# The third sequence's norm begun inside the last round of the second sequence's heads

## Chip, cores and metric

The kernel runs on the 8 cores of one Trainium2 chip. 24 sequences of 2048 tokens by 1024 channels are divided three to a core; the cores exchange nothing. The metric is device microseconds of the slowest core.

## What is computed

The reference is one layer of a hybrid encoder, applied to every sequence:

```python
h = _rms_norm(x, norm_mix)
q, k, v, g, u = jnp.split(h @ w_in, [512, 1024, 1536, 2048], axis=-1)
ret = _retention(q, k, v, g, gn_gain)      # 4 heads of 128, rotary, both directions, head norm, silu(g) gate
ssm = _s5(u, ...)                          # 32 groups of 16 channels, complex scan, both directions, gelu, GLU
x = x + jnp.concatenate([ret, ssm], -1) @ w_out
h = _rms_norm(x, norm_ffn)
x = x + _conv_ffn(h, w_up, conv_w, conv_b, w_down)   # 2816 wide, depthwise conv of width 3, gated gelu
y = _rms_norm(x, norm_final)
```

Only the first two lines, and the last head of the retention, are touched by the change. The norm of a token needs the mean square of its 1024 channels; `v` is one product of the normed `h` with a 1024x512 matrix.

## The kernel before

**Stages.** For each of its three sequences in turn, s = 0, 1, 2, a core does the norm with the values (`*_norm`), the S5 input u (`*_u`) and the heads (`*_heads`). After the third sequence's heads it goes through the three sequences again for the S5 output, the output projection and the FFN. Each engine has its own program in a fixed order written by hand (`pe_...`, `act_...`, `dve_...`, `pool_...`, and `sp_...` for the DMA queue of SyncE); an instruction that waits for a semaphore holds up all that stands behind it on its engine.

**The norm** works on 16 tiles of 128 tokens. For tile i: SyncE loads 512 KB of x into one of four buffers (`load_xt`, L490); ScalarE squares and sums it (`act_sq`, L965); GpSimd makes 1/sqrt of it in two tiny steps (`rstd`, L795, L797); VectorE scales x into a bf16 tile, one of two `hbs` (`dve_hb`, L1469); TensorE transposes it in 8 pieces (`norm_transpose`, L1823) into PSUM bank 0 or 1; ScalarE (even tiles, L975) or VectorE (odd ones, L1481) copies it into `hT`; TensorE multiplies by the value weights `wv` (8 matmuls of 512 columns, L1842) into bank 2 or 3; ScalarE (even, L979) or VectorE (odd, L1484) copies that into `V`. Buffer i mod 4 is loaded again once `dve_hb` of tile i is done. In the norm of s = 1 each tile also has 8 transposes that build S5 tables (`pe_sums`, L1815, with their copies L957 and L1504).

**The heads** are five rounds hh = 0 to 4 of 20 steps n. Round hh projects and rotates head hh and does the retention of head hh - 1, so the last round, hh = 4, has no projection: only retention of head 3. In it GpSimd finishes the rotation of head 3 (L842 to L848: eight items, twelve products and sums), TensorE turns the keys (L1968), ScalarE scales them (L1076); in steps 2 to 9 the chunk states (TensorE L1980, VectorE L1607/L1610, ScalarE L1081) and the scores (TensorE L1990, VectorE L1617) go on together; in steps 10 to 17 the outputs (TensorE L2008 to L2014). For each of four blocks of 512 tokens there follow: a square (ScalarE L1087), a mean over channels by matmul (L2027), Ln and Exp (ScalarE L1099, L1101), the scaled output (VectorE L1626) and the gate product (GpSimd L823). After the fourth SyncE stores the 2 MB of gated outputs (`store_mixr`, L629).

**Filling work of VectorE.** In the heads of s = 0 VectorE builds S5 tables between its other work (`dve_sums`, 41 products or sums of 128x1024, L1433), dealt out by `sum_ops`. In everything from the u of s = 1 to the heads of s = 2 it runs the first sequence's S5 scan (`scan_next`, L1655 to L1663), 116 instructions dealt out by `scan_ops` and by the loops of norm and u; the instructions 28 to 87 are tiny (128x64), the last 28 are large (128x960).

**The hand-over now.** In the last round of s = 0 and s = 1 two tiles of the next norm are squared and scaled; all transposes and values come after the round, behind step 19. SyncE loads tile 4 and all later ones after it has issued `store_mixr`. For s = 0 the tiles 1 to 3 also have to wait until `dve_sums` is done, since they share memory.

Of the kernel before, what the change touches and what calls it, by code (L numbers as in the profile page):

```python
# [8 lines left out]
F32 = mybir.dt.float32  # L9
# [34 lines left out]
def scan_ops(s, hh, n):  # L44
    if s == 1:
# [6 lines left out]
        return (1 if hh == 3 else 2) if n >= 10 else 0  # L52
# [28 lines left out]
CARRY_AT = {2: 6, 3: 8, 4: 8, 5: 6, 9: 7, 10: 7, 11: 7, 12: 7}  # L81

# [70 lines left out]
def emit(nc, counts):  # L153
# [42 lines left out]
    with contextlib.ExitStack() as st:  # L196
# [263 lines left out]
        def mean_bank(h, b4):  # L460
            return 3 if h == 3 and b4 % 2 else 4
# [30 lines left out]
        def load_nmix(sync, s):  # L492
            sync.dma_start(out=nmixb, in_=nmix_d.partition_broadcast(128)).then_inc(*l_nm(s))

        def load_wv(sync, s):
            if s == 1:
                sync.wait_ge(*cv_v[0])
            sync.dma_start(out=wv, in_=wI_unit(UNIT_V, 512)).then_inc(*l_wv(s))
# [6 lines left out]
        def sp_norm(sync, s):  # L505
# [7 lines left out]
            for i in range(NX, 16):  # L513
# [67 lines left out]
        def sp_heads(sync, s):  # L581
# [27 lines left out]
            if s < NSEQ - 1:  # L609
# [6 lines left out]
                load_wv(sync, s + 1)  # L616
# [151 lines left out]
        def pool_norm(gpsimd, s):  # L768
            for i in range(0 if s == 0 else AHEAD, 16):
# [35 lines left out]
        def pool_heads(gpsimd, s):  # L805
            for hh in range(5):
                for n in range(20):
# [83 lines left out]
        def act_program(scalar):  # L891
# [6 lines left out]
            for i in range(2):  # L898
                scalar.wait_ge(*l_wvf[0])
                scalar.activation(out=wv[:, i * 4:i * 4 + 4, :], in_=wvf[:, i * 4:i * 4 + 4, :], func=AF.Copy).then_inc(*c_act("wv", i))  # L900
# [65 lines left out]

        def act_norm(scalar, s):
            decays = act_decays(scalar)
            for i in range(19):
                if AHEAD <= i < 16:  # L970
                    act_sq(scalar, s, i)
                if 2 <= i < 18 and (s == 0 or i % 2 == 0):
                    t = i - 2
                    scalar.wait_ge(*p_tr[s, t])
                    scalar.activation(out=hT[:, :, t * 128:(t + 1) * 128], in_=pbb(t % 2).rearrange("p (k t) -> p k t", k=8), func=AF.Copy).then_inc(*a_hT(s, t))  # L975
                if i >= 3 and i % 2 == 1:
                    t = i - 3
# [1270 lines left out]
```

## Time and profile before

| what | value |
|---|---|
| runs shown, median (lowest to highest) | 2651.45 us (2650.01 to 2805.24) |
| profiled execution | 2648.06 us |
| its span, slowest core (core 2) | 2646.5 us |
| spans of all cores | 2636.4 to 2646.5 us |
| TensorE busy | 2380.0 us, 90% |
| VectorE / ScalarE / GpSimd busy | 68% / 48% / 34% |

The profile is of one execution. Its own time stands 1.6 us above the span of its slowest core and 3.4 us below the median of the runs. All rows further down are of core 2. Where the profile names PE, DVE, ACT, POOL and SP it means TensorE, VectorE, ScalarE, GpSimd and SyncE; PEclk is the granted TensorE clock as a share of full speed. In a timeline, the bracket behind a row gives the idle time of the engine before it and who ended it. Matmuls overlap, so in a timeline the distance from one start to the next tells more than a row's own duration.

### The profile page before, as it was taken

What the parts mean: (1) busy time and instruction counts of PE and PEld (TensorE: products, weight loads), DVE (VectorE), ACT (ScalarE), POOL (GpSimd) and SP (SyncE); (2) the same over time, 40 slices, a digit from 0 to 9 for tenths busy, and PEclk for the clock granted to TensorE, in tenths of its full rate; (3) what the DMA queues carried; (4) which work ended last, traced back from release to release, by engine and by line L of the source; (5) the groups of instructions that cost most, each with busy time, mean ns of one, the idle gap of its engine ahead of it and who ended that gap; (6) DMA issues with size and microseconds to landing.
All of it is one profiled execution on the core that took longest, in us unless ns stands there. A gap on an engine that the chain in (4) does not pass through costs nothing.

```text
span 2646.5 us, 39539 instructions; the slowest of 8 cores (2636.4 to 2646.5 us)
## 1 busy us (share of the span) xinstructions
PE 2380.0 (90%) x12744; PEld 1183.6 (45%) x12744; DVE 1804.9 (68%) x2371; ACT 1270.0 (48%) x1931; POOL 896.4 (34%) x962
## 2 busy tenths in 40 slices
PE   3798769876898699999999999999999999999998
PEld 1444336433554354444444544444444544444443
DVE  7667766777777545886797456976896356745752
ACT  4555554465446655551454355542552545533541
POOL 4207641476236521331232122331331113312330
PEclk9899979998999799999999999999999999999999
DMA  9822046686647384522423774414216765223212
GB/s 207 135 103 68 33 144 163 155 113 97 195 153 99 124 262 172 199 71 89 159 69 136 241 249 157 153 68 163 103 50 215 229 217 183 80 80 112 72 49 96
DMA packets 122375, 361.31 MB, mean 137 GB/s; under 512 B 22640, under 2 KB 52976, under 8 KB 107632
## 3 DMA queue, kind: packets, MB, share of 16 engines
q1 hardware_dynamic: 84336, 333.62, 37.5%
q0 software_dynamic: 37840, 25.17, 8.6%
q8 instruction: 109, 1.79, 0.3%
q14 instruction: 90, 0.74, 0.1%
HBM read 299.53 MB, written 112.71 MB: 156 GB/s over the span
## 4 chain that ended last, share of the span: by engine, by line
PE 74%; DVE 10%; issue 6%; ACT 5%; DMA 4%; POOL 1%; DVEq 0%; SPq 0%; ACTq 0%; POOLq 0%
PE ph L2152 31%; PE ph L2137 17%; PE ph L2102 6%; PE ph L1952 5%; PE ph L1873 3%; PE ph L1842 2%; PE ph L2085 1%; DVE big L1433 1%; DMA big<-x 1%; ACT big L1076 1%; DVE big L1598 1%; DMA big<-wU_s 1%; PE ph L1913 1%; DVE big L1626 1%; DVE big L1617 1%
## 5 line engine op out<-in xcount | busy, mean ns | idle before, releaser
L2152 PE MATMUL ph<-big 128*128 128x512 bf16 x4224 | 919.4, 381 | 15.9 <-DMA big<-wU_s 10.4
L2152 PEld LDWEIGHTS ph<-big 128*128 128x128 bf16 x4224 | 414.2, 98 | 520.0 <-issue 26.7
L2137 PE MATMUL ph<-big 128*128 128x512 bf16 x2112 | 457.0, 379 | 0.2 <-POOL big L884 0.2
L1749 DVE SCALAR_TENSOR_TENSOR big<-ph,big 128x1023 f32<-128x1023 f32 x264 | 338.1, 1281 | 143.2 <-ACT big L1196 85.3
L2137 PEld LDWEIGHTS ph<-big 128*128 128x128 bf16 x2112 | 206.6, 98 | 249.6 <-issue 0.9
L1952 PE MATMUL ph<-big 128*128 128x512 bf16 x1152 | 279.3, 389 | 20.7 <-DVE big L1598 18.3
L875 POOL TENSOR_TENSOR big<-big 128x1023 bf16<-128x1023 f32 x66 | 155.8, 2361 | 338.9 <-ACT big L1171 338.9
L795 POOL TENSOR_SCALAR big<-big 128x1 f32<-128x1 f32 x144 | 53.2, 370 | 624.3 <-ACT big L1178 376.3
L842 POOL TENSOR_TENSOR big<-big 128x512 bf16<-128x512 f32 x96 | 138.8, 1447 | 316.8 <-DVE big L1598 316.6
L1178 ACT ACTIVATE big<-big 128x1024 bf16<-128x1024 f32 x48 | 50.7, 1057 | 351.9 <-DVE big L1732 351.9
L1598 DVE TENSOR_TENSOR big<-ph,big 128x512 f32<-128x512 f32 x192 | 128.5, 683 | 81.8 <-ACT big L1057 66.4
L1732 DVE TENSOR_TENSOR big<-ph,big 128x512 f32<-128x512 f32 x96 | 61.8, 686 | 172.9 <-PE ph L2137 172.9
L1756 DVE SCALAR_TENSOR_TENSOR big<-ph,big 128x1024 f32<-128x1024 f32 x132 | 169.4, 1283 | 13.8
L1753 DVE SCALAR_TENSOR_TENSOR big<-ph,big 128x1023 f32<-128x1023 f32 x132 | 169.3, 1283 | 13.8
L1952 PEld LDWEIGHTS ph<-big 128*128 128x128 bf16 x1152 | 112.0, 100 | 146.5 <-issue 38.9
L2102 PE MATMUL ph<-big 128*128 128x512 bf16 x768 | 172.6, 379 | 3.6 <-DVE big L1686 3.6
L1196 ACT ACTIVATE big<-ph,big 128x1024 f32<-128x1024 f32 x132 | 157.8, 1196 | 0.0
L1202 ACT ACTIVATE big<-ph,big 128x1023 f32<-128x1023 f32 x132 | 157.8, 1196 | 0.0
L1195 ACT ACTIVATE big<-ph,big 128x1 f32<-128x1 f32 x132 | 46.4, 351 | 215.4 <-PE ph L2152 215.4
L1171 ACT ACTIVATE big<-big 128x1023 f32<-128x1023 f32 (+1 forms) x132 | 138.9, 1053 | 19.0 <-DVE big L1756 19.0
L884 POOL TENSOR_TENSOR big<-big 128x896 bf16<-128x896 f32 x66 | 137.6, 2085 | 0.0
L1842 PE MATMUL ph<-big 128*128 128x512 bf16 x384 | 104.9, 423 | 19.0 <-ACT big L975 19.0
(181 smaller groups left out, 3364.0 us busy)
## 6 DMA issues: line engine op xcount, KB each, us to landing
big<-wU_s SPq DMA_DIRECT2D x66, 1024.0 KB, 4.9
big<-x SPq DMA_DIRECT2D x96, 512.0 KB, 6.2
x_s<-big SPq DMA_DIRECT2D x48, 512.0 KB, 3.5
big<-x_s SPq DMA_DIRECT2D x48, 512.0 KB, 3.4
y<-big SPq DMA_DIRECT2D x48, 512.0 KB, 2.6
big<-wD_s SPq DMA_DIRECT2D x3, 5632.0 KB, 25.5
big<-s5far_s SPq DMA_DIRECT2D x6, 2048.0 KB, 10.9
big<-sx_s SPq DMA_DIRECT2D x6, 2048.0 KB, 9.9
```

The costliest lines, as they stand in the source:

```text
L875: gpsimd.tensor_tensor(out=aT[:, c, 0:HALF - 1], in0=A_[:, 1, 0:HALF - 1], in1=A_[:, 0, 0:HALF - 1], op=ALU.mult).then_inc(*g_cp(s, u))
L1196: scalar.activation(out=acc[u % 2][:, vg, 0:HALF], in_=z, func=AF.Identity, scale=cw[:, ch, 1:2], bias=cb[:, ch:ch + 1]).then_inc(*a_z(s, ...
L1202: scalar.activation(out=acc[u % 2][:, vg, 2:HALF + 1], in_=z[:, 1:HALF], func=AF.Identity, scale=cw[:, ch, 1:2], bias=cb[:, ch:ch + 1]).th ...
L1598: vector.tensor_tensor(out=dst, in0=pbf(PART[part, h, pi] % 4), in1=table[:, tb * 512:(tb + 1) * 512], op=ALU.mult).then_inc(*v_r(part, s, ...
L1749: vector.scalar_tensor_tensor(out=A_[:, vg, p + 1:p + 1 + n], in0=z[:, 0:n], scalar=cw[:, ch, 0:1], in1=A_[:, vg, p + 1:p + 1 + n], op0=AL ...
L1753: vector.scalar_tensor_tensor(out=A_[:, vg, 0:n], in0=z[:, 1:HALF], scalar=cw[:, ch, 2:3], in1=A_[:, vg, 0:n], op0=ALU.mult, op1=ALU.add). ...
L1756: vector.scalar_tensor_tensor(out=A_[:, vg, 0:HALF], in0=z, scalar=cw[:, ch, 2:3], in1=A_[:, vg, 0:HALF], op0=ALU.mult, op1=ALU.add).then_ ...
L1842: inst = tensor.matmul(pbf(2 + t % 2), lhsT=hT[:, kt, t * 128:(t + 1) * 128], rhs=wv[:, kt, :], start=kt == 0, stop=kt == 7)
L1952: inst = tensor.matmul(pbf(m % 4), lhsT=w, rhs=hT[:, kt, tb * 512:(tb + 1) * 512], start=kt == 0, stop=kt == 7)
L2102: inst = tensor.matmul(pbf(b * 2 + hf), lhsT=mixT[:, kt, i * 128:(i + 1) * 128], rhs=wo[:, kt, hf * 512:(hf + 1) * 512], start=kt == 0, st ...
L2137: inst = tensor.matmul(pbf(down_bank(i) + hf), lhsT=lhsT, rhs=wdn[:, c, hf * 512:(hf + 1) * 512], start=c == 0, stop=c == NCT - 1)
L2152: inst = tensor.matmul(ph[u % 2 * 2 + vg][:, hf * 512:(hf + 1) * 512], lhsT=wup[n % NWU][:, kt, vg, (c % 2) * 128:(c % 2 + 1) * 128], rhs= ...
```

## The change

Three things move, at both hand-overs (s = 0 to 1 and s = 1 to 2).

1. **More of the next norm inside round hh = 4.** New tables give the step n at which tiles are squared (`SQ_AT`), scaled (`HB_AT`), transposed (`TR_AT`) and multiplied (`VAL_AT`). For s = 2: squares of tiles 0 to 9 at steps 9 to 18, scaling of 0 to 8 at steps 10 to 18, transposes of 0 to 7 at steps 12 to 19, values of 0, 1, 2 at steps 15, 17, 19. For s = 1: squares of 0, 1, 2 at steps 6, 16, 18, scaling of 0 and 1 at 9 and 18, transposes and values of tile 0 alone at 11 and 19. The loops of the norm then start at `PRE` (1 and 8) and use `VAL_IN` and `SUM_IN`; the S5 table transposes of s = 1 come one tile later than before.
2. **Filling work moved from the end of round 4 to its beginning.** `scan_ops` for s = 1: four instructions at each of the steps 0 and 1 where two stood at each of the steps 10 to 19; the norm of s = 2 takes 36 in place of 21. `sum_ops` for s = 0: two at steps 0, 1, 9, 10 and 11 in place of one at each of 10 to 19.
3. **Buffers, banks, loads.** For s > 0 the scaled tiles and the norm's gain lie in the space of the projection weights, and `wv` in that of the scaled keys, so the gain is loaded earlier and `wv` later (after the last state). Tiles up to 5 (s = 1) and 12 (s = 2) are loaded before `store_mixr`. The mean of the fourth block goes to bank 7 in place of 3, which frees bank 3 for values.

```diff
 def scan_ops(s, hh, n):          # s == 1
-        return (1 if hh == 3 else 2) if n >= 10 else 0
+        if hh == 4:
+            return 4 if n < 2 else 0
+        return 1 if n >= 10 else 0
 def sum_ops(hh, n):
-    return 1 if n >= (10 if hh == 4 else 11) else 0
+    if hh == 4:
+        return 2 if n < 2 or 9 <= n < 12 else 0
+    return 1 if n >= 11 else 0
+PRE = {1: 1, 2: 8}
+SQ_AT = {1: {6: (0,), 16: (1,), 18: (2,)}, 2: {9: (0,), 10: (1,), ..., 18: (9,)}}
+HB_AT = {1: {9: (0,), 18: (1,)}, 2: {10: (0,), 11: (1,), ..., 18: (8,)}}
+TR_AT = {1: {11: (0,)}, 2: {12: (0,), 13: (1,), ..., 19: (7,)}}
+VAL_AT = {1: {19: (0,)}, 2: {15: (0,), 17: (1,), 19: (2,)}}
+VAL_IN = {1: {2: (1,), 3: (2,), ..., 16: (15,)},
+          2: {8: (3, 4), 9: (5, 6), 10: (7, 8), 11: (9, 10), 12: (11,), ..., 16: (15,)}}
+SUM_IN = {i: (i - 2,) for i in range(2, 16)}
+SUM_IN[16] = (14, 15)
-        hbs = [at(144 + 2 * i, 2048) for i in range(2)]
-        nmixb = at(148, 4096, F32)
+        hbs_of = [[at(kb + 2 * i, 2048) for i in range(2)] for kb in (144, 120, 120)]
+        nmix_of = [at(kb, 4096, F32) for kb in (148, 124, 124)]
-        wv = at(120, 8192, BF16, "p (k n) -> p k n", k=8)
+        wv_of = [at(kb, 8192, BF16, "p (k n) -> p k n", k=8) for kb in (120, 144, 144)]
 def mean_bank(h, b4):
-            return 3 if h == 3 and b4 % 2 else 4
+            return (4, 3, 4, 7)[b4] if h == 3 else 4
 def sp_norm(sync, s):
-            for i in range(NX, 16):
+            for i in range(NX + PRE.get(s, -1) + 1, 16):
 def sp_heads(sync, s):
                 sync.wait_ge(*p_grp["s", s, 3, 7])
-                load_wv(sync, s + 1)
+                load_nmix(sync, s + 1)
                 sync.wait_ge(*g_rot[s, 3, 0, 3])
                 load_wu(sync, s + 1)
                 sync.wait_ge(*p_kv[s, 3, 6])
-                load_nmix(sync, s + 1)
+                load_wv(sync, s + 1)
...
+                for i in range(NX, NX + PRE[s + 1] + 1):
+                    sync.wait_ge(*v_hb[s + 1, i - NX])
+                    load_xt(sync, s + 1, i)
                 store_mixr(sync, s)
 def pool_heads(gpsimd, s):
-                    if hh == 4 and s < NSEQ - 1 and n in ((11, 19) if s == 0 else (11, 12)):
-                        i = 0 if n == 11 else 1
-                        rstd(gpsimd, a_ss[s + 1, i], g_rs(s + 1, i), 0, i)
+                    if hh == 4 and s < NSEQ - 1:
+                        for i in SQ_AT[s + 1].get(n, ()):
+                            rstd(gpsimd, a_ss[s + 1, i], g_rs(s + 1, i), 0, i)
 def act_norm(scalar, s):         # s > 0
+            done = len(SQ_AT[s])
+            for i in range(PRE[s], 17):
+                while done < min(i + 3, 16):
+                    act_sq(scalar, s, done)
+                    done += 1
+                if i < 16 and i % 2 == 0:
+                    act_hT(scalar, s, i)
+                for t in VAL_IN[s].get(i, ()):
+                    if t % 2 == 0:
+                        act_val(scalar, s, t)
...
 def act_heads(scalar, s):        # behind act_ret of step n
-                    if s < NSEQ - 1 and hh == 4 and n in ((9, 19) if s == 0 else (9, 10)):
-                        act_sq(scalar, s + 1, 0 if n == 9 else 1)
+                    if s < NSEQ - 1 and hh == 4:
+                        for i in SQ_AT[s + 1].get(n, ()):
+                            act_sq(scalar, s + 1, i)
+                        for i in TR_AT[s + 1].get(n, ()):
+                            if i % 2 == 0:
+                                act_hT(scalar, s + 1, i)
+                        for i in VAL_AT[s + 1].get(n, ()):
+                            if i % 2 == 0:
+                                act_val(scalar, s + 1, i)
 def dve_norm(vector, s):         # s > 0
+            for i in range(PRE[s], 17):
+                if i + 1 < 16:
+                    dve_hb(vector, s, i + 1)
+                if i < 16 and i % 2 == 1:
+                    dve_hT(vector, s, i)
+                for t in VAL_IN[s].get(i, ()):
+                    if t % 2 == 1:
+                        dve_val(vector, s, t)
...
+                else:
+                    scan_next(vector, 4)
 def pe_val(tensor, s, t):
+            if t == 1 and s > 0:
+                tensor.wait_ge(*a_oln[s - 1, 3, 1])
 def pe_heads(tensor, s):         # behind pe_ret of step n
+                    if hh == 4 and s < NSEQ - 1:
+                        for i in TR_AT[s + 1].get(n, ()):
+                            norm_transpose(tensor, s + 1, i)
+                        for i in VAL_AT[s + 1].get(n, ()):
+                            pe_val(tensor, s + 1, i)
 def pe_ret(tensor, s, h, n):     # ahead of the mean of block b4
-                if h == 3 and b4 >= 2:
-                    tensor.wait_ge(*a_oln[s, h, b4 - 2])
+                if h == 3 and b4 == 2:
+                    tensor.wait_ge(*a_oln[s, h, 0])
+                if h == 3 and b4 == 3:
+                    tensor.wait_ge(*v_on[s, h, 1])
```

`dve_heads` does for the odd tiles what `act_heads` does for the even ones, and scales by `HB_AT`.

## Rows read from the trace of the kernel before

**Rows 1.** Page of the profile: busy us (share) xinstructions of each engine.
```profile
PE 2380.0 (90%) x12744; PEld 1183.6 (45%) x12744; DVE 1804.9 (68%) x2371; ACT 1270.0 (48%) x1931; POOL 896.4 (34%) x962
```
**Rows 2.** Windows: stretch, length, busy PE, PEld, DVE, ACT, POOL, clock, DMA share, GB/s.
```profile
650.00:660.00 10.00, 5.44 (x24) 2.65 (x24) 8.92 (x15) 5.19 (x9) 3.46 (x3) 0.50 0.01 3
...
683.00:707.00 24.00, 22.94 (x156) 11.62 (x155) 18.83 (x32) 14.49 (x24) 10.78 (x16) 1.00 0.68 234
```
**Rows 3.** Chain of waits, second hand-over: start us, us, what.
```profile
660.05 0.32 SPq L629
660.47 9.24 DMA big<-x
```
**Rows 4.** Timeline of VectorE, second heads: start us, us, instruction, count [idle before].
```profile
634.18 0.43 DVE L1607 COPY big<-ph 128x256 f32<-128x256 f32 x1 [4.02 <-PE ph L1980]
...
647.48 1.21 DVE L1660 TENSOR_TENSOR big<-big 128x64 f32<-128x64 f32 x1
...
657.32 0.28 DVE L1663 TENSOR_TENSOR big<-big 128x64 f32<-128x64 f32 x1
```
**Rows 5.** Timeline of GpSimd, same round.
```profile
629.31 1.28 POOL L848 TENSOR_TENSOR big<-big 128x512 bf16<-128x512 bf16 x1
...
638.95 1.17 POOL L848 TENSOR_TENSOR big<-big 128x512 bf16<-128x512 bf16 x1
...
647.41 1.16 POOL L823 TENSOR_TENSOR big<-big 128x512 bf16<-128x512 f32 x1 [2.61 <-DVE big L1626]
```
**Rows 6.** Timeline of ScalarE, same round and the norm behind it.
```profile
641.28 1.04 ACT L965 ACTIVATE big<-big 128x1024 bf16<-128x1024 f32 x1
...
643.57 1.06 ACT L1087 ACTIVATE big<-ph 128x512 bf16<-128x512 f32 x2
...
651.40 0.69 ACT L1099 ACTIVATE big<-ph,big 128x512 f32<-128x512 f32 x1 [0.54 <-DVE big L1626]
...
652.71 1.04 ACT L965 ACTIVATE big<-big 128x1024 bf16<-128x1024 f32 x1
...
653.75 1.00 ACT L975 ACTIVATE big<-ph 128x1024 bf16<-128x1024 bf16 x1
```
**Rows 7.** One line, L490 (loads of x), 600 to 712 us: issue to landing.
```profile
DMA to landing us min/median/max: 3.5/4.5/11.2
```
**Rows 8.** Timeline of TensorE, third sequence's norm and the start of u.
```profile
672.15 3.57 PE L1842 MATMUL ph<-big 128*128 128x512 bf16 x8 [4.83 <-ACT big L975]
...
678.51 0.61 PE L1823 MATMUL ph<-big 128*128 128x128 bf16 x8
678.96 1.89 PE L1842 MATMUL ph<-big 128*128 128x512 bf16 x8
...
706.94 5.34 PE L1873 MATMUL ph<-big 128*128 128x512 bf16 x24
```
**Rows 9.** Timeline of VectorE behind it: a step of the scan's last kind.
```profile
707.82 1.15 DVE L1655 TENSOR_TENSOR big<-big 128x960 f32<-128x960 f32 x1
```
**Rows 10.** Timeline of VectorE, last round of first heads.
```profile
331.01 1.71 DVE L1433 TENSOR_TENSOR big<-big 128x1024 f32<-128x1024 f32 x1
...
335.89 0.42 DVE L1607 COPY big<-ph 128x256 f32<-128x256 f32 x1 [2.23 <-PE ph L1980]
...
343.82 3.87 DVE L1433 TENSOR_TENSOR big<-big 128x1024 f32<-128x1024 f32 x3
```
**Rows 11.** Timeline of the SyncE queue, first hand-over.
```profile
362.05 1.28 SPq L490 DMA_DIRECT2D big<-x  x3
```
**Rows 12.** Chain of waits, first hand-over.
```profile
364.82 12.85 DMA big<-x
...
380.11 3.49 PE ph L1842 x8
```
**Rows 13.** Timeline of TensorE, second sequence's norm.
```profile
390.47 1.89 PE L1842 MATMUL ph<-big 128*128 128x512 bf16 x8
...
414.83 1.89 PE L1842 MATMUL ph<-big 128*128 128x512 bf16 x8
```

More of the change, by code:

```diff
@@ L768, in pool_norm @@
         def pool_norm(gpsimd, s):
-            for i in range(0 if s == 0 else AHEAD, 16):
+            for i in range(0 if s == 0 else len(SQ_AT[s]), 16):
                 rstd(gpsimd, a_ss[s, i], g_rs(s, i), 0, i)
@@ L1471, in dve_norm, with dve_val @@
+        def dve_val(vector, s, t):
+            vector.wait_ge(*p_v[s, t])
+            vector.tensor_copy(out=V[:, t, :], in_=pbf(2 + t % 2)).then_inc(*v_V(s, t))
         def dve_norm(vector, s):
[L1472 removed]
             if s == 0:
[L1474 to L1493 removed]
@@ L1498, in dve_sums_out, with dve_norm_first @@
+        def dve_norm_first(vector):
+            small = dve_s5_tables(vector)
+            for _ in range(5):
+                next(small)
+            for i in range(18):
+                if i < 16:
+                    dve_hb(vector, 0, i)
+                if i >= 2 and i % 2 == 1:
+                    dve_val(vector, 0, i - 2)
+                next(small, None)
+                next(small, None)
+            for _ in small:
+                pass
         def dve_sums_out(vector, kk):
@@ L1819, in norm_transpose @@
             tensor.wait_ge(*v_hb[s, i])
+            if i == 0 and s > 0:
+                tensor.wait_ge(*v_r["s", s - 1, 3, 7])
             if i >= 2:
@@ L1822, in norm_transpose, with pe_val @@
             for kt in range(8):
-                inst = tensor.transpose(out=pbb(i % 2)[:, kt * 128:(kt + 1) * 128], in_=hbs[i % 2][:, kt * 128:(kt + 1) * 128], identity=ident)
+                inst = tensor.transpose(out=pbb(i % 2)[:, kt * 128:(kt + 1) * 128], in_=hbs_of[s][i % 2][:, kt * 128:(kt + 1) * 128], identity=ident)
             inst.then_inc(*p_tr(s, i))
-        def pe_norm(tensor, s):
-            if s > 0:
-                tensor.wait_ge(*v_r["s", s - 1, 3, 7])
-            for i in range(17):
+        def pe_val(tensor, s, t):
+            if t == 0:
+                tensor.wait_ge(*(l_wv[s] if s > 0 else c_act["wv", 1]))
+            tensor.wait_ge(*norm_by(a_hT, v_hT, s, t))
+            if t == 1 and s > 0:
+                tensor.wait_ge(*a_oln[s - 1, 3, 1])
+            if t >= 2:
+                tensor.wait_ge(*done_by(a_V, v_V, t)[s, t - 2])
+            for kt in range(8):
+                inst = tensor.matmul(pbf(2 + t % 2), lhsT=hT[:, kt, t * 128:(t + 1) * 128], rhs=wv_of[s][:, kt, :], start=kt == 0, stop=kt == 7)
+            inst.then_inc(*p_v(s, t))
@@ L1830, in pe_norm @@
+        def pe_norm(tensor, s):
+            if s == 0:
+                for i in range(17):
+                    if i < 16:
+                        norm_transpose(tensor, s, i)
+                    if i > 0:
+                        pe_val(tensor, s, i - 1)
+                return
+            for i in range(PRE[s], 17):
                 if i < 16:
                     norm_transpose(tensor, s, i)
[L1832 to L1843 removed]
@@ L1844, in pe_norm @@
-                if s == 1 and i < 16:
-                    pe_sums(tensor, i)
+                for t in VAL_IN[s].get(i, ()):
+                    pe_val(tensor, s, t)
+                if s == 1:
+                    for kk in SUM_IN.get(i, ()):
+                        pe_sums(tensor, kk)
         def pe_u(tensor, s):
```

110 lines of the change are left out of this document (52 added, 58 removed).

## The prediction

> **What bounds the kernel now.** I read first the page: TensorE is busy for 90% of the span [rows 1], so over the whole only its idle places can be won. Then the windows, stage by stage. In the steady norm of the third sequence (683 to 707 us) TensorE is busy for 22.94 of 24 us at full clock: that stretch gives nothing. From 650 to 660 us it is busy for 5.44 of 10 at half clock, while VectorE is busy for 8.92 and the DMA engines for 0.01 [rows 2]. Then the chain of waits there: SyncE issues the 2 MB store at 660.05, and the first load of x behind it takes 9.24 us [rows 3]; TensorE stands 4.83 us until 672.15, and its first values run at half clock, 3.57 us for a tile that takes 1.89 at full clock [rows 8]. The first hand-over shows the same and worse: the load behind the store is 12.85 us of the chain, up to 377.7, and the values of tile 2 start at 380.11 [rows 12]. The change is about these two places; what follows them runs in a fixed order, so a shift of the norm's end should reach the end of the kernel.
>
> **Second hand-over, what the change adds in front.** Eight scan instructions now stand at steps 0 and 1, ahead of the first chunk state on VectorE. GpSimd is packed there: nine products from 629.31 to 638.95, one each 1.2 us [rows 5]. A scan instruction reads two SBUF tensors, and one that began 0.07 us after a GpSimd product (647.41, 1.16 us) took 1.21 us, to the end of that product [rows 4, 5]. So I take 8 x 1.2 = 9.6 us, of which the 4.02 us that VectorE stood idle ahead of 634.18 [rows 4] hide a part: the chain of states begins 5.6 us late (bounds: 0, if they slip through at 0.28 us each, 2.2 in all, which the idle time holds [rows 4]; 5.6). The GpSimd product that needs the late rotation comes last but two in the stretch, so it is just not delayed. The Trainium skill (SBUF — State Buffer, Who interferes with whom) has it that a VectorE instruction with two SBUF inputs is blocked for the whole length of a GpSimd instruction that reads SBUF. By that rule the delay is the 5.6 us; a plan that priced the eight at their free duration would make this hand-over 5.6 us better than my sum.
>
> **Then ScalarE sets the end of the round.** Its first square moves from 641.28 to 646.9 [rows 6]. Behind it, in program order: 10 squares x 1.04 (652.71 to 653.75) = 10.4; 4 head squares and 2 value copies x 0.53 (two in 1.06) = 3.2; 4 pairs of Ln and Exp x 1.31 (651.40 to 652.71) = 5.2; 4 copies of transposes x 1.0 = 4.0 [rows 6]. Sum 22.8, so ScalarE ends at 669.7 if it never waits. The loads can keep up: tile 4 is scaled for only after tile 0, at about 650, and with idle DMA engines a load lands in 4.5 us (3.5 at best) [rows 2, 7], just when square 4 comes up; I add 1 us: 670.7. VectorE in the same steps has nine scalings, but 12 scan instructions fewer than before, and is not last. `wv` is now loaded after the last state, at about 645, and needed at step 15 some 10 us later: hidden; if it were not, value 0 would wait for it. The moved norm gain, the tiny GpSimd steps queued behind gate products, the other PSUM bank of the fourth mean (it waits for a scaled output that is long done): 0, hidden by ScalarE's 22.8 us.
>
> **What is won there.** TensorE then has value 2 behind it and starts value 3 at about 673 (670.7, plus a transpose and a wait or two), before it was 678.96 [rows 8]: 6 us. It has 8 transposes left where 11 were: 3 x 0.45 (678.51 to 678.96) = 1.3. Against that, its busy share in the steps before is no better than in the 650 to 660 stretch, so I charge two value groups at half clock, 2 x (3.57 - 1.89) = 3.4 [rows 2, 8]. The rest runs as before, when 13 values and 11 transposes took 28.0 us (678.96 to 706.94) [rows 8]. VectorE was busy for 18.83 of 24 us there [rows 2]; with two tiles in ten fewer to scale and some 24 scan instructions more, 0.28 us each [rows 4], it comes to 15.4 + 6.7 = 22 of 28: TensorE still leads. Stores and late loads: tiles 13 to 15 are loaded behind the store at about 673, land 9 to 11 us later [rows 3, 7], and are wanted at about 690: hidden. Last, the 36 scan instructions of the norm reach three of the large kind, 1.15 us each [rows 9], right behind the last value; VectorE's first copy of the u stage comes that much later and TensorE waits about 1.4 us for it. Sum: 6.0 + 1.3 - 3.4 - 1.4 = **2.5 us** won. Bounds: 2.5 + 5.6 + 3.4 = 11.5 if the scan slips through and the clock is full; -3 in the case of late loads below.
>
> **First hand-over.** Four table products stand at steps 0 and 1 of the round. One cost 1.71 us beside GpSimd and 1.29 (3.87 for three) alone [rows 10]; with the wait on each other 4 x 1.8 = 7.2, minus 2.23 us idle ahead of 335.89 [rows 10] and plus 0.3 for the square of tile 0 now at step 6: the chain starts 5.3 us late (bounds 3.2 and 5.3). The last product of step 9 to 11 then ends at 343.8 + 5.3 + 5 x 1.29 + 1.3 (the scaling of tile 0) + 0.5 = 357.4; before, the loads that wait for it issued at 362.05 [rows 11]. So the loads of tiles 1 to 3 come 4.7 us earlier, the first lands 3.5 us later, since nothing else is in flight [rows 7], at 360.9. Now ScalarE's queue matters: at steps 16 and 18 it squares tiles 1 and 2, which wait for these loads, ahead of the last head square and two pairs of Ln and Exp. 360.9 + 2 x 1.04 + 0.5 + 2 x 1.31 = 366.1; with scaled output 0.7 and gate product 1.2, the store issues at 368.0, later than before. Tiles 4 and 5 are loaded ahead of it; the next, tile 6, is behind it and lands at 368.5 + 9.2 = 377.7. ScalarE squares 6 ahead of copying tile 4, so values of tile 4 start at 377.7 + 1.0 + 1.0 + 0.3 = 380.0. Before, values of tile 2 started there [rows 12]. The gain is two tiles of the steady pace, 24.36 us for eight (390.47 to 414.83) [rows 13], 6.1, minus 0.6 for table transposes that now trail by a tile: **5.5 us**. The price of the load decides: 9.24 us as at the second hand-over [rows 3], with nothing else in flight, or 12.85 us [rows 12], with three loads in flight. Now one is, so I take the nearer 9.2; with 12.85 the gain is 1.9.
>
> **Sum.** 5.5 + 2.5 = 8.0 us. The profiled execution took 2648.06 us and becomes 2640; the median of the runs shown stands 3.4 us above it, so I predict 2643.5.
>
> **Rivals.** (A) The forecast, 2637 to 2650 in a median: 0.5. (B) More is won: the scan instructions are not blocked one by one, and TensorE, fed in the last round, keeps its clock. Then 11.5 at the second hand-over and 5.5 + 2.1 at the first, 19 in all: 2632. For it, some 128x64 scan rows beside GpSimd end early; against it, rows 4 and 5, and the half clock of 650 to 660. 0.25. The skill's rule above speaks against it. (C) Slower: ScalarE stands in its queue for loads of x. The place is square 4 and square 8 in the last round of the second heads, the price 9.2 us a load in place of 4.5, and the case decides from about 6 us a load. Then square 4 ends at 660.5, square 8 about 12 us later, value 3 of TensorE starts at 678.5, and with clock and scan the norm ends 3 us later than before. At the first hand-over the same load costs all of its 5.5. Together 3 us slower: 2654.5. For it, such loads took 9.24 and 12.85 us at the two hand-overs [rows 3, 12]; against it, DMA engines at 0.01 ahead of it [rows 2]. 0.17. (D) Nothing: the gain is given back in a later stage that waits for a transfer, for instance the converted up-projection weights, issued from GpSimd during the same heads. Time 2651. Against it: they are issued relative to the heads and shift with them. 0.08.
>
> **Numbers.** No case comes near 2% (53 us), which is about what a measurement of this kernel can tell from no change: faster 0.01, same 0.97, slower 0.02, the last for a stall that I don't see. The range takes A with its bounds, B down to one or two us short of its end, and most of C: 2629 to 2656.
>
> **What would show it.** In the changed profile: 128x64 scan instructions at the start of the last round 1.1 to 1.2 us long, and the first L1607 copy there about 5 us later relative to the end of the projections; ScalarE over 90% busy from its first square to the end of that round; DMA 4 to 5 us for loads of x there; transposes of tile 8 at about 671 against the old clock of the trace; at the first hand-over a second stall of TensorE, now at tile 4 and not 2, still begun by the load behind the store. What makes it wrong: a load of over 6 us inside the round, or a state chain that begins on time.

## The result, and the profile of the changed kernel

The changed kernel takes 2640.14 us (median of 6 executions, 2638.05 to 2642.59), the kernel before 2652.04 us beside it (2651.21 in the four of its six that enter the ratio). The ratio is 0.996 with a 95% interval of 0.9949 to 0.997, so 8 to 13.5 us are won, within the 2% taken for "same". The forecast was 2643.5 us and a gain of 8.0. Some executions of either kernel, over 2700 us, ran with the cores of one die at a lower clock and are left out of all ratios.

One profiled execution scatters by several us for reasons that no edit touches, so the kernels are compared stretch by stretch. Each row below is the median over the eight cores of one profiled execution, worked out from the starts of named instructions: **K** is the last scaled output of head 2, at the end of the round before the last (L1626, after the change L1693), **R** VectorE's first chunk-state copy of the last round (L1607, now L1674), **u** the first matmul of the u stage (L1873, now L1950), **K2** the same as K in the third sequence's heads. Times in us.

| stretch | before | after | difference |
|---|---|---|---|
| first hand-over, K to R | 5.5 | 11.1 | +5.6 |
| first, R to u | 85.4 | 75.4 | -10.0 |
| **first, K to u** | 90.9 (88.2 to 94.3) | 86.5 (85.2 to 89.0) | **-4.4** |
| u to K, second heads | 204.6 | 204.8 | +0.2 |
| second hand-over, K to R | 5.5 | 10.5 | +5.0 |
| second, R to u | 71.3 | 60.3 | -11.0 |
| **second, K to u** | 76.8 (76.3 to 81.0) | 70.8 (70.6 to 71.9) | **-6.0** |
| u to K2 | 184.1 | 187.0 | **+2.9** |
| K2 to the end | 1750.2 | 1749.2 | -1.0 |

The sum is -8.3, of which the three places in which work was moved make -7.5. In the stretches on which nothing was changed the kernels differ by what one profile differs from the next: from the start to the first K it is 333.3 us before and 334.3 changed, and between 333.3 and 338.9 in the twelve profiles of this document, which all have the same program there.

The experiments below leave some of these stretches as they are in the changed kernel, and so show how far a median can be trusted. First K to u is 86.3 to 87.7 us in six profiles (this one and 1, 2, 6, 8, 10), second K to u 70.8 to 71.3 in six (this one and 1, 3, 4, 7, 10), u to K2 186.5 to 187.0 in eight (this one and 2, 3, 4, 5, 7, 8, 10). Against the one profile of the kernel before, the differences are then -3.2 to -4.6, -5.5 to -6.0 and +2.4 to +2.9. The metric takes the slowest core, and that won more than the mean core did: over the executions in the ratio of experiment 10 (ten of the kernel before, five of the changed one) the mean span of all cores fell by 9.5 us, the mean of the slowest by 11.0.

The page of the changed kernel has the same engine at the top as [rows 1]:

```profile
span 2641.0 us, 39539 instructions; the slowest of 8 cores (2625.7 to 2641.0 us)
PE 2382.4 (90%) x12744; PEld 1186.8 (45%) x12744; DVE 1813.6 (69%) x2371; ACT 1270.4 (48%) x1931; POOL 894.6 (34%) x962
```

Second hand-over, windows of core 7 (start and end, length, busy us and instructions of TensorE, its weight loads, VectorE, ScalarE and GpSimd, then granted clock, DMA share, GB/s). The first window is the added work, the next three the last round, the last the norm after it:

```profile
633.60:644.10 10.50, 2.88 (x20) 2.05 (x20) 9.98 (x13) 3.56 (x6) 10.21 (x10) 0.50 0.00 0
644.10:650.00 5.90, 4.81 (x30) 2.79 (x30) 5.90 (x19) 2.30 (x6) 1.11 (x1) 0.58 0.51 181
650.00:660.00 10.00, 6.46 (x47) 4.06 (x48) 6.76 (x12) 9.11 (x17) 5.80 (x8) 0.79 0.62 199
660.00:676.00 16.00, 12.47 (x80) 6.79 (x77) 13.08 (x13) 13.26 (x24) 12.43 (x14) 0.81 0.67 198
676.00:704.30 28.30, 26.81 (x168) 13.62 (x169) 23.61 (x51) 14.16 (x23) 8.23 (x14) 1.00 0.65 241
```

Against [rows 2] the DMA engines work in the round (0.62 where they had 0.01), and TensorE's granted clock, 0.8 in the mean, changes between its two levels of 1.2 and 2.4 GHz: on this core it is 1.00 from 650 to 655 and 0.58 from 655 to 660. From 676 it is the full one. The window of [rows 2] at half clock is not the whole round before, and the two rounds are best compared at the same place. Here are the last 10 us up to the last scaled output, before (core 2) and changed (core 7):

```profile
647.88:657.88 10.00, 4.98 (x29) 2.76 (x27) 8.81 (x16) 6.29 (x11) 2.99 (x3) 0.60 0.01 3
```

```profile
665.74:675.74 10.00, 7.01 (x43) 3.51 (x41) 9.31 (x10) 9.18 (x16) 7.94 (x9) 0.83 0.64 190
```

In front of the round stand the eight scan instructions, on VectorE:

```profile
634.65 1.04 DVE L1730 TENSOR_TENSOR big<-big 128x64 f32<-128x64 f32 x1
635.80 1.03 DVE L1722 TENSOR_TENSOR big<-big 128x64 f32<-128x64 f32 x1
636.71 1.35 DVE L1724 TENSOR_TENSOR big<-big 128x64 f32<-128x64 f32 x1
638.16 1.20 DVE L1727 TENSOR_TENSOR big<-big 128x64 f32<-128x64 f32 x1
...
644.10 0.41 DVE L1674 COPY big<-ph 128x256 f32<-128x256 f32 x1
```

Each of the four runs beside one product of GpSimd (a gate product, L841, or one of the rotation, L860 to L866) and ends 0.1 us behind it:

```profile
634.29 1.28 POOL L866 TENSOR_TENSOR big<-big 128x512 bf16<-128x512 bf16 x1
635.53 1.18 POOL L841 TENSOR_TENSOR big<-big 128x512 bf16<-128x512 f32 x1
636.67 1.26 POOL L860 TENSOR_TENSOR big<-big 128x512 bf16<-128x512 f32 x1
638.08 1.16 POOL L864 TENSOR_TENSOR big<-big 128x512 bf16<-128x512 bf16 x1
```

TensorE leaves the round with tile 8's transposes at 676.07, and its next two value groups take 3.62 us together (1.73 each from start to start). The 4.83 us stall behind the store and the group of 3.57 us [rows 8] are gone. (Tiles count from 0: these are the values of tiles 3 and 4.) The last two rows are the u stage with its new wait:

```profile
676.07 0.61 PE L1892 MATMUL ph<-big 128*128 128x128 bf16 x8 [0.17 <-issue]
676.51 3.62 PE L1904 MATMUL ph<-big 128*128 128x512 bf16 x16
...
704.30 5.34 PE L1950 MATMUL ph<-big 128*128 128x512 bf16 x24
...
711.05 14.01 PE L1950 MATMUL ph<-big 128*128 128x512 bf16 x64 [1.41 <-DVE big L1573]
```

### The profile page after: what moved, and what is told of

Same layout as the page of the kernel before. It is cut to its first block, busy times and chain, and to the rows that moved or that the text cites. A ratio compares the mean times of both kernels' runs of the same rounds, so it can differ in the third digit from the quotient of the medians.

```text
span 2641.0 us, 39539 instructions; the slowest of 8 cores (2625.7 to 2641.0 us)
## 1 busy us (share of the span) xinstructions
PE 2382.4 (90%) x12744; PEld 1186.8 (45%) x12744; DVE 1813.6 (69%) x2371; ACT 1270.4 (48%) x1931; POOL 894.6 (34%) x962
## 4 chain that ended last, share of the span: by engine, by line
PE 74%; DVE 10%; issue 6%; ACT 5%; DMA 4%; POOL 1%; DVEq 0%; SPq 0%; ACTq 0%; POOLq 0%
PE ph L2236 32%; PE ph L2221 17%; PE ph L2186 6%; PE ph L2034 5%; PE ph L1950 3%; DMA big<-x 2%; PE ph L1904 2%; DVE big L1478 1%; PE ph L2169 1%; ACT big L1121 1%; PE ph L1990 1%; DMA big<-wU_s 1%; DVE big L1665 1%; DVE big L1684 1%; PE ph L2194 1%
## 5 line engine op out<-in xcount | busy, mean ns | idle before, releaser
L1816 DVE SCALAR_TENSOR_TENSOR big<-ph,big 128x1023 f32<-128x1023 f32 x264 | 338.2, 1281 | 141.1 <-ACT big L1241 82.4
L860 POOL TENSOR_TENSOR big<-big 128x512 bf16<-128x512 f32 x96 | 139.0, 1448 | 326.3 <-DVE big L1665 326.2
```

Source lines behind the costliest of these rows:

```text
L1816: vector.scalar_tensor_tensor(out=A_[:, vg, p + 1:p + 1 + n], in0=z[:, 0:n], scalar=cw[:, ch, 0:1], in1=A_[:, vg, p + 1:p + 1 + n], op0=AL ...
```

## The experiments

Each kernel is the changed one with the edit shown. The first eight were profiled once each for their stretches, whose medians are compared with the table above; the last two were timed in five rounds. "K to u" is said of the hand-over named.

**1. Three of the four scan instructions behind the last values of the third norm left out there.** The scan's order is kept, so all behind them come three places later, and the large ones go out one by one in the u stage.

```
-                    scan_next(vector, 4)
+                    scan_next(vector, 4 if i < 16 else 1)
```

> The changed kernel, but the last step of the third sequence's norm takes one scan instruction in place of four, so the three 128x960 ones run later, in the u stage and the third heads, as in the kernel before. Measured as medians over the eight cores, from the start of the third sequence's u stage to the first state copy of its last round: 189.7 us before, 192.5 in the changed kernel. Theory (VectorE's backlog of large scan instructions behind the norm holds up its copies for TensorE): 189.7 to 190.3, the wait of 1.4 us at the fourth tile of u gone and those at its end shorter, the kernel some 2.5 us faster than the changed one. Rival (the 2.8 us come from elsewhere, for instance the clock or the loads of the scan's tables): 192 or more, nothing won.

Measured: u to K2 goes from 187.0 to 183.6 us, K to u of the second hand-over stays (70.8). TensorE's break at the fourth tile of u is gone:

```profile
699.64 17.00 PE L1950 MATMUL ph<-big 128*128 128x512 bf16 x78
```

So the three large scans ahead of u cost not the 1.4 us of the visible wait, but 3.4 us in all: u to the start of the heads is 43.6 where the changed kernel has 45.8, and the heads take 139.9 where it has 141.2.

**2. The eight scan instructions of steps 0 and 1 moved to the end of the last round.**

```
-            return 4 if n < 2 else 0
+            return 1 if n >= 12 else 0
```

> The changed kernel, but the eight scan instructions at steps 0 and 1 of the second heads' last round stand one each at steps 12 to 19. From the last scaled output of head 2 to the first state copy: 5.5 us before, 10.5 changed; from that copy to the start of the third u stage: 71.3 before, 60.3 changed. Theory (each of the eight waits for a GpSimd product, and the round's later part is set by ScalarE, with room on VectorE): the first stretch is 5.5 again, the second 60 to 62, since eight instructions take 2.3 us of VectorE and a few are blocked by gate products; the kernel 3.5 to 5 us faster than the changed one. Rival (the round's end is set by VectorE and the loads, and the early place was the right one): the second stretch grows to 65 or more and the gain is given back.

Measured: K to R falls from 10.5 to 5.5, R to u grows from 60.3 to 61.6, so 3.7 us are won. VectorE waits again its 4.02 us, and scan instructions away from a product of GpSimd are short. One beside a gate product takes 0.93:

```profile
634.37 0.42 DVE L1674 COPY big<-ph 128x256 f32<-128x256 f32 x1 [4.02 <-PE ph L2062]
...
647.23 0.27 DVE L1730 TENSOR_TENSOR big<-big 128x64 f32<-128x64 f32 x1
...
664.75 0.93 DVE L1724 TENSOR_TENSOR big<-big 128x64 f32<-128x64 f32 x1
```

The seven others are 0.26 to 0.27 us. So the delay in front was that each instruction waited for the product beside it. This is what the Trainium skill (SBUF — State Buffer, Who interferes with whom) has for a VectorE instruction with two SBUF inputs beside a GpSimd instruction that reads SBUF. The trace agrees: seven of the eight took 1.03 to 1.35 us beside GpSimd, and one that came up in the middle of a product 0.63. Away from the products it is 0.27.

**3. The two early pairs of table products moved back to steps 12 and 13 of the first hand-over.**

```
-        return 2 if n < 2 or 9 <= n < 12 else 0
+        return 2 if 9 <= n < 14 else 0
```

> The changed kernel, but the four table products at steps 0 and 1 of the first heads' last round stand at steps 12 and 13 (two a step from 9 to 13). From the last scaled output of head 2 to the first state copy: 5.5 us before, 11.1 changed; from there to the second u stage 85.4 before, 75.4 changed. Theory: the first stretch is 5.5 again; the products end at about the same time as in the changed kernel, since the 5.6 us won in front are spent on four products of 1.3 us behind; so the loads of tiles 1 to 3 come no earlier and the sum of both stretches stays within 1.5 us of 86.5. Rival (the early products cost a full 5.6 us, as the early scan instructions did at the other hand-over): the sum falls by 3 us or more.

Measured: K to R 5.5 in place of 11.1, R to u 82.4 in place of 75.4, together 87.9 against 86.5. The early products delay the chain of states by 5.6 us and give back at least that later. That they give back more is not shown, as six profiles with the early products have 86.3 to 87.7. The rival, that their delay is simply lost, fell.

**4. The loads of tiles 6 and 7 issued ahead of the 2 MB store at the first hand-over.**

```
-            for i in range(NX + PRE.get(s, -1) + 1, 16):
+            for i in range(NX + PRE.get(s, -1) + (3 if s == 1 else 1), 16):
...
-                for i in range(NX, NX + PRE[s + 1] + 1):
+                for i in range(NX, NX + PRE[s + 1] + (3 if s == 0 else 1)):
```

> The changed kernel, but at the first hand-over tiles 6 and 7 are loaded ahead of the 2 MB store as well. From the first sequence's last scaled output to the second u stage: 59.3 us before, 49.7 changed. Theory (the load behind the store, 9.9 us, holds up ScalarE at square 6 and so the values of tile 4): that wait shrinks to one load of 4 to 5 us; the store now delays tile 8, for which the queue has 6 us more: 45 to 47, the kernel 3 to 4 us faster than the changed one. Rival (the wait only moves from tile 4 to tile 6, or VectorE's pace of 3.05 us a tile binds from there on): 49 to 50, nothing won.

Measured: K to u 87.0 in place of 86.5, of which the part from the last scaled output to u is 50.1 in place of 49.7: nothing won. The changed kernel, core 7, waits at tile 4:

```profile
391.95 2.55 PE L1904 MATMUL ph<-big 128*128 128x512 bf16 x8 [2.26 <-ACT big L987]
```

This kernel, core 5, waits at tile 6:

```profile
398.96 3.19 PE L1904 MATMUL ph<-big 128*128 128x512 bf16 x8 [2.53 <-ACT big L987]
```

The late load was not taken away: it is now that of tile 8 (7.3 to 10.7 us over the cores) in place of tile 6, and only the place of the wait moved.

**5. In both later norms ScalarE copies the transposes of an even tile before it squares the tile two behind it.**

```
+                if i < 16 and i % 2 == 0:
+                    act_hT(scalar, s, i)
...
-                if i < 16 and i % 2 == 0:
-                    act_hT(scalar, s, i)
```

> The changed kernel, but in the norms of the second and third sequence ScalarE copies the transposes of tile i ahead of squaring tile i + 2. Theory (at the first hand-over the copy of tile 4 waits only because square 6, which waits for the load behind the store, stands ahead of it in ScalarE's queue): TensorE's wait at the values of tile 4 vanishes, but tile 6 itself is still late, so the last scaled output to second u stage goes from 49.7 to 48 to 49; the third norm stays at 28.6 us. Rival (the square is the urgent one, and moving it behind the copy delays scaling on VectorE, which sets the pace): both stretches grow, by 1 us or more each.

Measured: from the last scaled output to u 49.7 us, as in the changed kernel. Waits of TensorE from 380 to 425 us on core 7 (us in total, times, longest). The changed kernel:

```profile
PE ph L1892 <- DVE big L1514: 4.7, 5, 3.3
PE ph L1904 <- ACT big L987: 2.3, 1, 2.3
```

This kernel has no wait on ScalarE at all, and ends no sooner, against both theories. Its waits on L1514, VectorE's scaling, have grown by as much: 6.9 us in 7 waits on this core. Tile 6 is still late, so this edit too leaves the late load in place.

**6. The second hand-over as in the kernel before, the first as changed.** Tables of steps, count of early loads and the scan's places are set back; the new places of buffers and weights stay.

```
-PRE = {1: 1, 2: 8}
+PRE = {1: 1, 2: 0}
...
+                elif 2 <= i < 16:
+                    scan_next(vector, 2 - i % 2)
```

> The changed kernel with the second hand-over as in the kernel before (two tiles squared and scaled in the last round, no transposes or values there, no loads of x ahead of the store, two scan instructions at each of steps 10 to 19, 21 in the norm); the first hand-over is the changed one. Theory (the two hand-overs add up independently): last output of head 2 to second u stage 86.5 to 87; at the second hand-over from the last output of head 2 to the third u stage 76.8 us as before, in place of 70.8; u stage to the next such output 184.1 in place of 187.0; so this kernel is 4.4 us faster than the one before and 3.1 slower than the changed one. Rival (one hand-over's gain depends on the other, for instance through the time at which converted weights are written): the second hand-over differs from 76.8 by more than 1.5.

Measured: 2656.75 us in one execution, in which the first K comes at 338.9 us, 4.6 later than in the changed kernel, though no edit reaches there. The first hand-over is 86.3 us and u to K2 183.5, both as expected. But the second takes 80.2 us, not 76.8. The expectation's threshold was passed, yet the cause is not the load behind the store. At its stall TensorE waits 3.6 to 6.8 us over the eight cores (mean 4.8), in the kernel before 3.1 to 7.2 (mean 4.4). From the values after that stall to the start of the norm's last two value groups it takes 32.0 to 33.4 us (median 32.8), in the kernel before 30.4 to 31.7 (median 30.6), and the waits in that part are 2.8 to 3.0 us against 0.6 to 1.3. They recur at every second tile, core 7:

```profile
690.59 0.61 PE L1893 MATMUL ph<-big 128*128 128x128 bf16 x8 [0.55 <-DVE big L1515]
...
695.72 0.61 PE L1893 MATMUL ph<-big 128*128 128x128 bf16 x8 [0.62 <-DVE big L1515]
```

The order of VectorE's work shows why. In the kernel before, the steps of the norm that copy transposes have two scan instructions and those that copy values have one. My undo counts the steps from the other end by one, so the two stand behind the copy of values (core 3):

```profile
688.40 0.69 DVE L1523 CAST big<-ph 128x512 bf16<-128x512 f32 x1 [0.88 <-PE ph L1905]
689.01 0.26 DVE L1725 TENSOR_TENSOR big<-big 128x64 f32<-128x64 f32 x1
689.37 0.28 DVE L1728 TENSOR_TENSOR big<-big 128x64 f32<-128x64 f32 x1
689.55 1.28 DVE L1515 SCALAR_TENSOR_TENSOR big<-big 128x1024 bf16<-128x1024 f32 x1
```

The copy waits for the values, and the scaling that the transposes after next wait for is behind both: one scan instruction more, some 0.3 us, in that step. Seven such steps are 2.1 us. So 2.2 of the 3.4 us are my misplaced instruction by the rows (it was not tried by itself), 0.4 the wait at the stall, and 0.8 was not followed further. The 80.2 is no price of the change, and the gain of the second hand-over stays measured against the kernel before. Its length there varied from 76.3 to 81.0 between cores, where the changed one is within 1.3 us.

**7. The power pieces of the S5 tables moved from the second norm to the first six tiles of the u stage behind it.** This takes VectorE work out of the norm and changes nothing else.

```
-            powers = dve_block_powers(vector)
...
-                    if i >= 4:
-                        next(powers, None)
...
+            powers = dve_block_powers(vector)
...
+                if s == 1 and t < 6:
+                    next(powers, None)
+                    next(powers, None)
```

> The changed kernel, but the eleven small pieces of S5 power computation that VectorE does between the tiles of the second norm stand at the first six tiles of the u stage behind it. From the first sequence's last scaled output to the second u stage: 59.3 us before, 49.7 changed. Theory (VectorE's work per tile sets that norm's pace, so that neither the later store nor the earlier copy could gain): each of eleven tiles is 0.5 to 0.8 us shorter, the pace falls from 3.05 to about 2.7 us, bounded by TensorE's 2.6; the stretch is 44 to 46. Of it one or two us may come back in the u stage (204.8 to 206.5 from its start to the next last output of head 2). Rival (the loads of x or ScalarE set the pace): 49 to 50.

Measured: from the last scaled output to u 46.3 in place of 49.7 (3.4 won, a little less than expected; the six profiles with this hand-over unchanged have 49.7 to 50.3), K to u 83.6, u to K unchanged at 204.8. Steady tiles of this kernel, core 7, then of the changed one:

```profile
398.57 1.89 PE L1905 MATMUL ph<-big 128*128 128x512 bf16 x8
...
401.19 1.89 PE L1905 MATMUL ph<-big 128*128 128x512 bf16 x8
...
403.81 1.89 PE L1905 MATMUL ph<-big 128*128 128x512 bf16 x8
```

```profile
404.71 1.89 PE L1904 MATMUL ph<-big 128*128 128x512 bf16 x8
...
407.45 1.89 PE L1904 MATMUL ph<-big 128*128 128x512 bf16 x8
...
410.15 0.61 PE L1892 MATMUL ph<-big 128*128 128x128 bf16 x8 [0.36 <-DVE big L1514]
410.59 1.89 PE L1904 MATMUL ph<-big 128*128 128x512 bf16 x8
```

2.62 us a tile against 2.74 and 3.14, on average 3.0 over the six tiles from 404.71 to 422.71. In these VectorE is busy for 16.01 of 18.00 us (core 7, columns as above):

```profile
404.70:422.70 18.00, 16.83 (x148) 10.16 (x145) 16.01 (x27) 13.12 (x20) 9.44 (x13) 1.00 0.30 89
```

So VectorE's work per tile sets the pace of the second norm from there on. What the late load of tile 6 costs can be read from the cores, 48 in the six profiles with this hand-over, from the last scaled output to u:

| load of tile 6, issue to landing | cores | last scaled output to u |
|---|---|---|
| 7.3 to 8.4 us | 15 | 48.5 to 50.2, mean 49.5 |
| 8.6 to 9.4 us | 22 | 49.4 to 50.4, mean 49.8 |
| 9.5 us | 4 | 50.2 to 51.4, mean 50.5 |
| 9.8 to 10.4 us | 7 | 50.6 to 52.6, mean 51.7 |

Up to 9.4 us the length of the load hardly shows in the time at which u begins, from 9.8 us on it does. The median load is 8.9. No run took the late load away, so what the change would win without it stays open.

**8. The squares of tiles 0 to 9 of the third sequence over 512 of 1024 columns.** This leaves out half of the channels in their mean squares, and takes 0.42 us of ScalarE from each.

```
+            w = 512 if s == 2 and i < 10 else 1024
```

> The changed kernel, but the squares of tiles 0 to 9 of the third sequence take half the columns; the mean squares of these tiles are those of half the channels. It takes some 0.43 us from each of ten instructions of ScalarE in the second heads' last round. First state copy of that round to its last scaled output: 31.8 us in the changed kernel, 23.7 before. Theory (ScalarE, over 90% busy from its first square, sets the end of the round): 31.8 - 10 x 0.43 = 27.5 to 28.5, and the third u stage 3 to 4 us earlier. Rival A (the four buffers and the loads of x set it): 31 or more. Rival B (VectorE, blocked by gate products in its scaling of tiles, sets it): 30 to 31.

Measured: R to the last scaled output 30.5 in place of 31.8, K to u 69.5 in place of 70.8. Both lie outside the scatter (31.8 to 32.2 and 70.8 to 71.3 in the profiles with this round unchanged). Of 4.2 us taken from ScalarE 1.3 came through. The number is in Rival B's range, but the rows show the loads of Rival A: the rest turned into waits for x, here on core 2:

```profile
650.46 0.63 ACT L984 ACTIVATE big<-big 128x512 bf16<-128x512 f32 x1 [2.51 <-DMA big<-x]
...
660.41 0.63 ACT L984 ACTIVATE big<-big 128x512 bf16<-128x512 f32 x1 [1.51 <-DMA big<-x]
```

With the third one they sum to 4.2 us on that core (2.5 to 4.5 over the eight), where the changed kernel has 1.4 (1.4 to 2.7). ScalarE is the bound of the round by some 1.3 us. Right behind it stands the ring of four buffers: scaling, load of 4.0 to 4.5 us (median by core of the changed kernel), square, rstd, scaling.

**9. Edits 1, 2 and 7 together.**

> The changed kernel with three of the single edits together: the eight scan instructions at steps 12 to 19 of the second heads' last round, one scan instruction in place of four at the last step of the third norm, and the S5 powers of the second norm in the u stage behind it. Alone they took 3.7, 3.6 and 2.9 us from their stretches. Theory (the stretches lie one behind the other on the path of every core, and touch no common engine time): last output of head 2 to second u stage 83.6, last output of head 2 to third u stage 67.1, u stage to the next such output 183.4; 10.2 us faster than the changed kernel, 2630 where that one takes 2640, ratio to the kernel before 0.992. Rival (a part is given back where one edit frees an engine that the next one needs, or in the FFN, whose loads of converted weights come earlier against their conversion): 5 us or less.

Measured: 2636.87 us in the median of 7 executions, 2633.57 in that of the four that enter the ratio (2632.9 to 2636.87). Ratio to the kernel before 0.9926, interval 0.9909 to 0.9943. The stretches are 83.5, 66.9 and 183.7 us: the three gains of 3.0, 3.9 and 3.3 us stand side by side, 10.2 in all. In the executions it is 9.2 us faster than the changed kernel beside it (2642.74 by the same median), which is as expected. All of its executions in the ratio are faster than all of the changed kernel's, but both are within 2% of the kernel before. (Experiment 1 alone had taken 3.4 us by the table, not the 3.6 that the expectation names.)

**10. The changed kernel again, beside 9.**

> The changed kernel once more, on the same chip as the three edits together, for the comparison of the two. All theories: ratio to the kernel before 0.995 to 0.997, and the three stretches 86.5, 70.8 and 187.0 us.

Measured: 2642.82 us, ratio 0.9957 (0.9941 to 0.9974); stretches 87.4, 71.3 and 186.5 us, within 0.9 of the first profile. With the ranges given below the table of stretches this holds up experiments 1, 2 and 7 (2.9 to 3.7 us) and 8 (1.3 us in stretches that scatter by 0.5), and not the 1.4 us of 3.

## Why the forecast held, and which of its steps did not

**The size** is right: 8.0 forecast, 7.5 in the stretches that the change touches, 8 to 13.5 in the timed runs. The terms agree less well than their sum, and that the sum fits so well is in part luck: in the second hand-over a misread row, which made the gain 2.6 us too large, and a charge of 3.4 us that did not come nearly cancel.

**Scan in front of the second round: right.** 5.6 us forecast, +5.0 measured, and seven of the eight instructions took 1.03 to 1.35 us, as [rows 4, 5] had led to expect. Experiment 2 takes it away and wins 3.7.

**Table products in front of the first round: right.** 5.3 forecast, +5.6 measured. That they give their delay back later (experiment 3) was in the forecast's 4.7 us of earlier loads.

**ScalarE sets the end of the round: half right.** I had 22.8 + 1 us from the first square to the end of ScalarE's round. It took 25.4 on core 7 (651.14 to 676.5), and ScalarE was busy for 22.35 us of it, 88% and not over 90%. The wait for the loads, for which I had added the 1, is 1.57 us once on core 7 (1.4 to 2.7 over the cores), and 0.80 more is a wait for the last values:

```profile
661.59 1.06 ACT L983 ACTIVATE big<-big 128x1024 bf16<-128x1024 f32 x1 [1.57 <-DMA big<-x]
```

The load price of 4.5 us was right [rows 7], but ten tiles in a ring of four buffers go round it twice, and I charged it once. Experiment 8 shows it next in line.

**What value 3 could win, 6 us: misread.** I took the row at 678.96 [rows 8] for the values of tile 3. It is tile 4's; tile 3's stand here (kernel before, core 2):

```profile
675.52 1.06 PE L1823 MATMUL ph<-big 128*128 128x128 bf16 x8
676.37 2.30 PE L1842 MATMUL ph<-big 128*128 128x512 bf16 x8
```

So my start at 673 was worth 3.4 us and not 6, and the 28.0 us to u hold 12 value groups, not 13. Measured from K (medians over the cores) the values of tile 3 went from 46.7 to 43.1 us, 3.6 won, and from there to u it takes 27.8 in place of 30.2.

**Two value groups at half clock, 3.4 us: wrong.** Values 3 and 4 took 1.73 us each. I argued that TensorE's busy share in the round would be no better than from 650 to 660 [rows 2]. It was: over the eight cores TensorE is busy for 6.5 to 7.0 of the last 10 us of the round, at a granted clock of 0.83, where it was 4.9 to 5.2 at 0.59 to 0.65. In the 15 us behind the last scaled output it is busy for 14.7 to 14.8 at the full clock, where it was 6.3 to 8.9 at 0.61 to 0.73. This part of Rival B came true. K to u won 6.0 us, where the forecast has 2.5 + 1.4 = 3.9 ahead of the scan's charge in u.

**Three large scans ahead of u, 1.4 us: the mechanism right, the term too small.** The wait at the fourth tile measured 1.41 us. The whole cost is 2.4 to 2.9 us by the stretches and 3.4 by experiment 1. I priced only the first wait that I could name, not what comes late behind it.

**First hand-over, "the price of the load decides": wrong but for the slowest loads.** I forecast 5.5 us, or 1.9 with a slower load. Measured were 4.4 us (3.2 to 4.6 with the other profiles), with this chain of waits on core 7 (start, us, what):

```profile
365.73 4.36 DMA big<-x
...
379.58 9.92 DMA big<-x
...
391.95 2.55 PE ph L1904 x8
```

The load behind the store took 9.92 us on this core and 8.9 in the median of the eight, near the 9.2 that I took, and the second stall did come at tile 4, up to 2.3 us long and 0 on some cores. It began later than I had it. The load was issued 3.9 us after the last scaled output and not 2.6 as before: rstd of tile 2 now stands ahead of the last gate product on GpSimd, and the load waits for the scaling of tile 2, which takes 2.03 us beside that product. I had put both at next to nothing. The values of tile 4 started 52.1 us after K, where I had them at the place of tile 2's before, 49.7. Behind them 6.8 us came back and not 5.5. And the price decides only where it is above 9.4 us, by the table of cores in experiment 7: below that it hardly shows in the time at which u begins. Experiments 4 and 5 left the late load in place and won nothing, and experiment 7 won 3.4 us with it where it was. The pace came from VectorE, which my sum had only as "the steady pace" [rows 13] of eight tiles in 24.36 us. I took that for given and never asked what sets it.

**The rivals.** C (ScalarE stands 9.2 us for each load) fell: loads in the round landed in 4.0 to 4.5 us (median by core). D (nothing) fell, since the later stages shift with the heads (K2 to the end 1750.2 and 1749.2). B is true in its clock at the second hand-over and false in its unblocked scans.

## What to carry to other kernels

Ask of a steady pace which engine sets it before pricing an earlier transfer into it: here VectorE's share of a tile did, so how long the late load took hardly mattered below 9.4 us, moving VectorE's table work out bought 3.4 us, and one 0.27 us instruction at the wrong step of each pair seems to have cost 2.2. Put small two-input VectorE instructions where GpSimd is idle, since beside packed products each costs a product's length. And when a piece of work is moved ahead of a stage, price the whole stage behind it, not the first wait: 1.41 us of wait were 2.4 to 3.4 of delay. Count the tiles to the row from which a gain is taken: here one tile too far made 3.4 us into 6.

## What the runs showed of the hardware that was not expected

- **The blocking goes both ways.** A rstd of one element a partition on GpSimd (L815) took 1.37 us while VectorE scaled a tile, and 0.57 us elsewhere. And a scaling that takes 1.28 us alone took 1.68 to 2.03 where a gate product ran in its time (the second row is core 7 of the changed kernel, the first core 2 of experiment 8):

```profile
644.12 1.37 POOL L815 TENSOR_TENSOR big<-big 128x1 f32<-128x1 f32 x1
```

```profile
668.52 2.03 DVE L1514 SCALAR_TENSOR_TENSOR big<-big 128x1024 bf16<-128x1024 f32 x1 [0.37 <-POOL big L815]
```

- **The clock held behind the round, not in all of it.** From R to the last scaled output the granted clock is 0.73 to 0.83 over the eight cores, not far from 0.71 to 0.79 before. The difference is at its end and behind it: in the 15 us behind the last scaled output it is 1.00 with TensorE busy for 14.7 to 14.8 us, where it was 0.61 to 0.73 with 6.3 to 8.9.
- **A load behind the 2 MB store** took 12.1 to 16.1 us over the cores of the kernel before at the first hand-over, where three loads of x were in flight ahead of the store. Elsewhere it took 7.3 to 11.5 us (both hand-overs of the changed kernel and of experiments 6 and 10, the second of the kernel before), and 4.0 to 4.5 us (median by core) with no store ahead of it. Where between 7.3 and 11.5 it falls was not explained.
